# Opening norm inverted before it is spread, substitution steps moved ahead of the first own tile, own tiles copied out by ScalarE

**Trace summary.** The page is one execution under the profiler, slowest core; times in us unless marked ns, Lnnn a source line. Parts: engine busy times, 40 slices in busy tenths (PEclk is TensorE's granted clock), DMA queues, the critical chain, the costliest instruction groups (busy, mean ns, idle before and its releaser), DMA issues.

```text
span 1159.6 us, 16143 instructions; the slowest of 8 cores (1148.5 to 1159.6 us)
## 1 busy us (share of the span) xinstructions
PE 1099.7 (95%) x6472; PEld 904.9 (78%) x6472; DVE 698.5 (60%) x969; ACT 419.1 (36%) x541; POOL 54.5 (5%) x64
## 2 busy tenths in 40 slices
PE   3889999999999999899999999999998899999997
PEld 1667888888888888688888888767777899888785
DVE  4997675766776765524324253525858764656887
ACT  4333223313331322222021144354563234337666
POOL 0000000000000000000000023000011200110000
PEclk9899999999999999899999999999999899989999
DMA  7012222232313223842141212110035553699980
GB/s 233 19 55 73 96 87 70 76 109 73 110 73 109 76 70 117 242 167 91 37 163 55 75 44 64 42 38 17 5 74 142 134 130 75 193 344 314 342 329 19
DMA packets 56030, 132.85 MB, mean 115 GB/s; under 512 B 29035, under 2 KB 31083, under 8 KB 50708
## 3 DMA queue, kind: packets, MB, share of 16 engines
q1 hardware_dynamic: 53296, 124.14, 33.5%
q10 hardware_dynamic: 2660, 7.67, 2.5%
HBM read 116.59 MB, written 15.20 MB: 114 GB/s over the span
## 4 chain that ended last, share of the span: by engine, by line
PE 78%; DVE 11%; ACT 4%; issue 3%; DMA 3%; SPq 1%; POOL 0%; DVEq 0%; ACTq 0%
PE psum L1071 18%; PE psum L1072 18%; PE psum L1073 18%; PE psum L1067 16%; PE psum L1062 2%; PE psum L1064 2%; PE psum L1063 2%; DVE sub_t L2295 1%; DVE sub_x L2299 1%; DMA up_full<-in_ffn_up 1%; ACT high_slot L1895 1%; DMA xl_scr<-sub_n 1%; DVE low_slot L2460 1%; DVE xs L2083 1%; DMA x_low<-xl_scr 1%
## 5 line engine op out<-in xcount | busy, mean ns | idle before, releaser
L1071 PE MATMUL psum<-b_high,up_high 128*128 128x512 f32 x616 | 242.7, 394 | 9.5 <-DVE up_low L2133 3.7
L1072 PE MATMUL psum<-b_low,up_high 128*128 128x512 f32 x616 | 242.0, 393 | 0.0
L1073 PE MATMUL psum<-b_high,up_low 128*128 128x512 f32 x616 | 241.9, 393 | 0.0
L1071 PEld LDWEIGHTS psum<-b_high,up_high 128*128 128x128 f32 x616 | 117.0, 190 | 36.3 <-issue 7.5
L1071 PE MATMUL psum<-unit_high,down_high 128*128 128x512 f32 x352 | 138.1, 392 | 5.1 <-DVE down_low L2168 5.1
L1616 ACT ACTIVATE up_high<-up_full 128x1024 fp32r<-128x1024 f32 (+1 forms) x66 | 76.8, 1194 | 179.6 <-DVE up_full L2127 137.4
L1072 PE MATMUL psum<-unit_low,down_high 128*128 128x512 f32 x352 | 137.9, 392 | 0.0
L1073 PE MATMUL psum<-unit_high,down_low 128*128 128x512 f32 x352 | 137.7, 391 | 0.0
L1073 PEld LDWEIGHTS psum<-b_high,up_low 128*128 128x128 f32 x616 | 117.0, 190 | 24.9
L1072 PEld LDWEIGHTS psum<-b_low,up_high 128*128 128x128 f32 x616 | 117.1, 190 | 24.3
L2133 DVE TENSOR_TENSOR up_low<-up_full,up_high 128x1024 fp32r<-128x1024 f32 (+1 forms) x66 | 90.4, 1398 | 3.4 <-ACT up_high L1616 1.0
(11 more groups left out here) (321 smaller groups left out, 1635.2 us busy)
## 6 DMA issues: line engine op xcount, KB each, us to landing
slot<-in_tail SPq DMA_DIRECT2D x17, 2048.0 KB, 14.5
up_full<-in_ffn_up SPq DMA_DIRECT2D x44, 512.0 KB, 3.9
unit_full<-hid_scr SPq DMA_DIRECT2D x11, 1024.0 KB, 7.8
hid_scr<-stage SPq DMA_DIRECT2D x10, 1024.0 KB, 3.9
down_full<-in_ffn_w SPq DMA_DIRECT2D x16, 512.0 KB, 5.4
raw<-in_w_in ACTq DMA_DIRECT2D x13, 512.0 KB, 5.0
raw<-in_w_in SPq DMA_DIRECT2D x9, 512.0 KB, 4.0
xs<-in_xT SPq DMA_DIRECT2D x8, 512.0 KB, 13.3
```

Source lines behind the costliest of these rows:

```text
L1071: pe.matmul(acc, weights_high, high, start=first, stop=False)
L1072: pe.matmul(acc, weights_high, low, start=False, stop=False)
L1073: return pe.matmul(acc, weights_low, high, start=False, stop=last)
```

**Timings so far.**

- time, median of 3 runs: 1159.76 us (1157.99 to 1238.54)
- profiled execution: time, span of its slowest core: 1161.42 us, 1159.6 us
- spans of the 8 cores: 1148.5 to 1159.6 us
- TensorE matmuls busy: 1099.7 us (95%)
- VectorE busy: 698.5 us (60%)
- ScalarE busy: 419.1 us (36%)
- share of the chain that ended last: PE 78%, DVE 11%, ACT 4%, issue 3%, DMA 3%

**Computes.**

```python
D_MODEL = 1024
SEQ = 1024
...
def rms_norm(x, g):
    xf = x.astype(jnp.float32)
    y = xf * lax.rsqrt(jnp.mean(xf * xf, axis=-1, keepdims=True) + RMS_EPS)
    return (y * g.astype(jnp.float32)).astype(x.dtype)
...
        h = h + 0.5 * swiglu(rms_norm(h, norm_ffn1[i]), ffn1_w1[i], ffn1_w3[i], ffn1_w2[i])
        n = rms_norm(h, norm_mix[i])
        z = n @ w_in[i]
        y_rwkv = rwkv7_group(z[..., :RWKV_COLS], shift_mu[i], ...
...
    def step(S, inp):
        r_t, d_t, k_t, v_t, kk_t, a_t = inp
        sa = jnp.einsum('bhvk,bhk->bhv', S, -kk_t)
        S = (S * d_t[:, :, None, :]
             + sa[..., None] * (kk_t * a_t)[:, :, None, :]
             + v_t[..., None] * k_t[:, :, None, :])
        y_t = jnp.einsum('bhvk,bhk->bhv', S, r_t)
        return S, y_t
```

**Change tried.**

- Opening. ScalarE takes the root of the mean square on one partition alone (x_root). TensorE turns it to one column for each 128 positions (turn_root: 4 products), VectorE inverts 128x4 values in place of 128x512, and TensorE spreads the inverse back over the partitions (spread_x: 4 products with the identity); VectorE scales x with it out of PSUM. The first root is taken ahead of two of the splits of weights, the first inversion ahead of three of them, and the second half's spread stands behind the first product.
- Substitution. sub_in and the first 8 of the 31 steps of the first batch stand ahead of own tile 0; the rest is merged with the steps around it at 1.7 in place of 2.6 for each. The transposing copy at its head (sub_in) goes from VectorE to ScalarE.
- Own tiles. Their input a_own is scaled by the inverse root beforehand (keep: 8 operations of 128x129 in place of one of 128x1032), and the tiles are copied out of PSUM by ScalarE without a factor.

```diff
--- before.py
+++ after.py
@@ -141,11 +141,11 @@
...
     steps += [turned[0], pbk[half + 1], cum[half + 2], gram[0], grams[half], pbk[half + 2], cum[half + 3], values[0],
-              grams[half + 1], pbk[half + 3], own_tiles[0], turned[1], grams[half + 2], gram[1], grams[half + 3], ("sub_load", 1)]
+              grams[half + 1], pbk[half + 3], *sub[0][:9], own_tiles[0], turned[1], grams[half + 2], gram[1], grams[half + 3], ("sub_load", 1)]
     early = [p_turned[1], own_tiles[1], values[1]]
...
         early += [turned[c], gram[c], own_tiles[c], p_turned[c], values[c]]
-    steps += merge(early, sub[0], 2.6)
+    steps += merge(early, sub[0][9:], 1.7)
     steps += [("place", c) for c in range(half)]
...
@@ -402,7 +402,8 @@
...
                            for name, dt in (("up_low", F32R), ("up_full", F32)))
-        x_rs = place_at("x_rs", 32, [P, 2, NB], F32)
+        x_root = place_at("x_root", 32, [P, 2, NB], F32)
+        x_rs = place_at("x_rs", 36, [P, 2, NB // P], F32)
         x_sq = [place_at(f"x_sq{i}", kb, [P, 4, NB], F32) for i, kb in enumerate((40, 56, 96, 196))]
...
@@ -524,7 +525,7 @@
...
 
-        x_in = {k: sem(f"x_{k}") for k in ("scaled", "sum", "high", "low")}
+        x_in = {k: sem(f"x_{k}") for k in ("scaled", "sum", "high", "low", "rstd")}
         up_loaded = [[sem(f"up_loaded{w}{f}") for f in range(2)] for w in range(2)]
...
@@ -1091,6 +1092,20 @@
...
 
+            def turn_root(h):
+
+                pe.wait_ge(norm["rooted"], h + 1)
+                for b in range(NB // P):
+                    done = mm(psum[:, h, b:b + 1], x_root[0:1, h, b * P:(b + 1) * P], ones[0:1, :])
+                done.then_inc(x_in["rstd"], 1)
+
+            def spread_x(h):
+
+                pe.wait_ge(norm["inverted"], h + 1)
+                for b in range(NB // P):
+                    done = mm(psum[:, 4 + h, b * P:(b + 1) * P], x_rs[:, h, b:b + 1].to_broadcast([P, P]), ident[:])
+                done.then_inc(x_in["rstd"], 1)
+
             def up_product(v, p):
...
@@ -1556,9 +1571,14 @@
...
             pe.wait_ge(made, 8)
-            for h in range(HALVES):
-                mean_squares(h)
-            for v, p in UP_ORDER:
+            mean_squares(0)
+            turn_root(0)
+            spread_x(0)
+            mean_squares(1)
+            turn_root(1)
+            up_product(*UP_ORDER[0])
+            spread_x(1)
+            for v, p in UP_ORDER[1:]:
                 up_product(v, p)
...
@@ -1622,7 +1642,7 @@
...
                 act.wait_ge(norm["spread"], h + 1)
-                act.activation(x_rs[:, h, :], psum[:, 4 + h, :], ACT.Sqrt, bias=rms_eps[:]).then_inc(norm["rooted"], 1)
+                act.activation(x_root[0:1, h, :], psum[0:1, 4 + h, :], ACT.Sqrt, bias=rms_eps[0:1, :]).then_inc(norm["rooted"], 1)
 
...
@@ -1852,6 +1872,20 @@
...
                 drain(key, y_out[:, k, :], take(key)[:, 0:C])
+
+            def sub_in(h):
+                act.wait_ge(sub_loaded, 16 * (h + 1))
+                when(act, m["sub_step"], h * 2 * (SUB - 1))
+                act.activation(sub_u[:], sub_n[h][:].rearrange("p i j -> p j i"), ACT.Copy).then_inc(m["sub_turned"], 1)
+
+            def own_tile(n):
+                width, key = C + 1 if n < 5 else C, (("own", n), 0)
+                if n == 0:
+                    act.wait_ge(m["ends"], 2 * CHUNKS)
+                    act.wait_ge(m["kp"], KR * HALVES)
+                    last = (("w", OWN), 0)
+                    act.wait_ge(drained(last), nth(last))
+                drain(key, z_own[:, n, 0:width], take(key)[:, 0:width])
 
...
@@ -1973,12 +2007,11 @@
...
                 square_x(0, q)
-            for piece in range(3):
+            high_up(1, 0)
+            root_x(0)
+            for piece in (1, 2):
                 high_up(1, piece)
-            for q in range(2):
-                square_x(1, q)
-            root_x(0)
-            for q in range(2, X_PARTS):
+            for q in range(X_PARTS):
                 square_x(1, q)
...
@@ -2037,7 +2070,7 @@
...
             parts = {"win": win, "keep": keep, "tanh": tanh, "a": rate, "ksq": key_squares, "knorm": key_root,
-                     "kp": rate_part, "w": decay, "N": copy_gram,
+                     "sub_in": sub_in, "own": own_tile, "kp": rate_part, "w": decay, "N": copy_gram,
                      "cum": decay_exps, "nat": copy_natural, "Mv": copy_key_values, "pnat": copy_p,
...
@@ -2074,14 +2107,14 @@
...
             def invert_x(h):
-                dve.wait_ge(norm["rooted"], h + 1)
-                dve.reciprocal(x_rs[:, h, :], x_rs[:, h, :]).then_inc(norm["inverted"], 1)
+                dve.wait_ge(x_in["rstd"], 2 * h + 1)
+                dve.reciprocal(x_rs[:, h, :], psum[:, h, 0:NB // P]).then_inc(norm["inverted"], 1)
 
...
 
-                dve.wait_ge(norm["inverted"], h + 1)
+                dve.wait_ge(x_in["rstd"], 2 * h + 2)
                 dve.scalar_tensor_tensor(out=xs[:, k, half(h)], in0=xs[:, k, half(h)], scalar=vec("norm_ffn1", k),
-                                         in1=x_rs[:, h, :], op0=ALU.mult, op1=ALU.mult).then_inc(x_in["scaled"], 1)
+                                         in1=psum[:, 4 + h, :], op0=ALU.mult, op1=ALU.mult).then_inc(x_in["scaled"], 1)
 
...
@@ -2227,10 +2260,11 @@
...
             def keep():
-                g = VECTORS["norm_mix"]
-                dve.tensor_tensor(a_own[:], hT[:, :, T - C - 1:T],
-                                  vecs[:, g:g + KD].unsqueeze(2).to_broadcast([P, KD, C + 1]),
-                                  ALU.mult).then_inc(m["own_kept"], 1)
+                dve.wait_ge(norm["inverted"], 2 * HALVES)
+                for k in range(KD):
+                    done = dve.scalar_tensor_tensor(out=a_own[:, k, :], in0=hT[:, k, T - C - 1:T], scalar=vec("norm_mix", k),
+                                                    in1=rs[:, 1, NB - C - 1:NB], op0=ALU.mult, op1=ALU.mult)
+                done.then_inc(m["own_kept"], 1)
 
...
@@ -2281,8 +2315,6 @@
...
             def sub_in(h):
-                dve.wait_ge(sub_loaded, 16 * (h + 1))
-                dve.tensor_copy(sub_u[:], sub_n[h][:].rearrange("p i j -> p j i")).then_inc(m["sub_turned"], 1)
                 dve.wait_ge(m["sub_turned"], h + 1)
...
@@ -2346,18 +2378,6 @@
...
                                       by_parity(gv[:], e), ALU.add).then_inc(drained(key), 1)
-
-            def own_tile(n):
-                width, first = (C + 1, 0) if n < 5 else (C, 1)
-                key = (("own", n), 0)
-                if n == 0:
-
-                    dve.wait_ge(m["ends"], 2 * CHUNKS)
-                    dve.wait_ge(m["kp"], KR * HALVES)
-                    last = (("w", OWN), 0)
-                    dve.wait_ge(drained(last), nth(last))
-                dve.tensor_tensor(z_own[:, n, 0:width], take(key)[:, 0:width],
-                                  rs[:, 1, NB - C - 1 + first:NB - C - 1 + first + width], ALU.mult).then_inc(drained(key), 1)
 
...
@@ -2504,10 +2524,10 @@
...
             up_sums(1)
+            dve.wait_ge(vecs_ready, 16)
+            invert_x(0)
             for piece in range(3):
                 low_up(1, piece)
-            dve.wait_ge(vecs_ready, 16)
-            invert_x(0)
             for k in range(HK + 2):
...
@@ -2589,7 +2609,7 @@
...
                      "sub": sub, "sub_out": sub_out, "wsplit": low_win, "X32b": merge_32, "X64b": merge_64, "Ra": from_state,
-                     "AB": added_parts, "S": next_state, "own": own_tile,
+                     "AB": added_parts, "S": next_state,
                      "own_gate": bonus, "own_q": own_gram, "sgu_v": normalize_v, "sgu_mix": gate_mixed,
...
```

**Estimate beforehand.** TensorE, busy 95% of the span, was taken as the bound, so only its idle places pay: 2.1 us in the opening and 7 in mixing, from 1159.8 us, gave about 1150.5 us, range 1145.5 to 1157.

**After the run.** Faster: a run takes 0.6% less time than it did.

The change made the kernel a little faster: 1151.25 us in place of 1159.91 us (medians of 6 executions each), a ratio of 0.994 with a 95% interval of 0.9913 to 0.9968. The profiled execution took 1153.91 us, and its slowest core, core 6, spanned 1152.1 us. "The median core" is the median of these cores of one trace, "the mean core" the mean span of these cores over all executions.

A forecast was written before the change was run, and what follows sets the result against it.

The forecast's parts named there:

- the opening at 2.1 us: Opening: the second half's scaling starts near 44 us instead of 46.3, and about 2.1 us is kept down the chain.
- the mixing stage at 7 us: Mixing: x_low comes about 7 us earlier, TensorE's idle falls by about 7 us, and this stays in the time.
- The first product's start: Opening: TensorE's turn needs the second half's root, so the product starts near 37.8 us, 2.0 us earlier and not 4.
- The credit for the inverse: Opening: short inverse replaces a 3.35 us reciprocal, but scaling waits for its spread to near 44 us; 2.1 us kept.
- The substitution's end: Mixing: it sets x_low; starting about 5 us earlier, with copy (about 1 us) and four own tiles (0.3 us each) moved.
- x_low would come about 7 us earlier: Mixing: x_low, the substitution's result, for which TensorE waits 2.5 us, follows the substitution's end and comes about 7 us earlier.
- 7 of 8.2 us of idle: Mixing: TensorE idles 5.0 us of 890 to 900 and 3.2 us of 910 to 918; about 7 us of this goes.
- The own tiles: Mixing: four own tiles of 0.3 us each go from VectorE to ScalarE, part of x_low's 7 us.
- The way to be slower: ScalarE, in order, waits for substitution input and own tiles, delaying copies for TensorE; two 3 us waits give about 1164 us.

**Why the forecast time came out right and its parts did not.**

The main cause of the measured gain is the opening, where VectorE's queue became about 5 us shorter. With the opening alone the kernel's ratio was 0.9948, with the whole change 0.994. The opening alone took 5.8 us off the mean core, and the mixing stage alone put 1.2 us on.

- *The time.* 1150.5 us was forecast within 1145.5 to 1157, and 1151.25 us was measured (the two terms, 2.1 and 7 from 1159.8 us, add up to 1150.7). That the time came out is luck. Both terms were mis-sized, in opposite directions: the opening at 2.1 us, where the last product with the up weights (up product) came 5.3 us earlier, and the mixing stage at 7 us, where the end of the second batch of substitution moved by 0.4 us and the input projection gave 1.1 us back. By these stages the sum is 5.3 - 1.1 + 0.4 = 4.6 us. Even the 0.4 us is no more than traces differ: two kernels with the old mixing stage, the opening alone and the kernel with products of no use in the opening, ended that batch 83.7 us behind the projection, as the changed kernel did (84.1 us in the one trace before). The rest of the fall in the medians of the device time, which is that of the slowest core, is not traced to the change: five cores of the one trace before had a late stall of about 6 us, and a kernel with the same old mixing stage had none.
- *The first product's start was right, and the wrong thing to measure.* The prediction said that TensorE's turn of the second root would hold the first product to 2.0 us earlier; in the median core it came at 38.0 us in place of 40.4 us, 2.4 us earlier. But that start does not set the stage's end. VectorE's queue does: it holds the scalings, the splits of the scaled input into a low part (b_low) and then the splits of the next weights (up_low), and TensorE's last wait in the up products is 2.3 us for up_low. That wait ended at 92.0 us in the median core before and at 87.1 us after. The first b_low split moved by 3.7 us, the third by 4.5 and the last by 5.0 us (from 73.2 to 68.2 us).
- *The credit for the inverse was cut down for a wait that hardly came.* The prediction had the second half's scaling wait for its spread behind the first product to near 44 us, and so kept 2.1 us. In the median core the scaling started at 42.5 us in place of 46.9 us, 4.4 us earlier, and on five of eight cores VectorE did not wait for the spread at all; on the other three it waited 0.3 to 0.8 us.
- *The clock was no cause in the opening.* With the old opening and TensorE kept busy by products of no use, the time lost to a low clock fell from 6.8 to 3.4 us, as in the changed kernel, and the last up product still came at 471.1 us (471.4 before). The Trainium skill, "TensorE: Matmul & The Clock Gate", section "What's actually happening", says that the array runs at 1.2 GHz when it has been idle and at 2.4 GHz when it has been busy; the granted clocks of 0.50 and 1.00 agree. That a faster clock buys nothing ahead of a wait is what the run adds.
- *The substitution's end moved by 4.0 us and not by 7.* The prediction summed an earlier start (5 us), a transposing copy gone to ScalarE (1 us) and four own tiles gone (0.3 us each). The first step did start 4.5 us earlier behind the input projection. But the steps need the copy (sub_u, made from sub_n), so that it left VectorE's busy time and not the chain. Core 0, the copy before, then the copy and the first step after:

```profile
873.92 1.07 DVE L2285 COPY sub_u<-sub_n 128x1024 f32<-128x1024 f32 x1
```
```profile
864.06 2.02 ACT L1879 ACTIVATE sub_u<-sub_n 128x1024 f32<-128x1024 f32 x1
866.12 0.19 DVE L2327 TENSOR_TENSOR sub_t<-sub_u,sub_x 128x31 f32<-128x31 f32 x1 [3.22 <-ACT sub_u L1879]
```

  ScalarE took 2.0 us for it in place of 1.1 us, and VectorE stood 3.2 us in front of the first step on every core, though the data had landed 6 to 9 us before the copy began. From the first step to the batch's end it took 27.0 us in place of 26.3 us: the own tiles were gone, and one more pair of mask operations (mq, 1.3 us) stood between the steps.
- *And x_low did not follow.* The prediction said that x_low would come about 7 us earlier. The batch goes by DMA through a scratch and comes back as x_low, and this way took longer: on core 0 14.1 us in place of 12.3 us from the store's issue to the landing of the last block that TensorE waited for, in the median core 14.2 in place of 12.6 us. TensorE had waited 0.6 us for it on core 0; now it waited 5.0 us and came out with its clock halved. The chain of waits of core 0, before and then after, in start us, us and what:

```profile
910.91 4.16 DMA x_low<-xl_scr
915.08 0.14 issue
915.21 0.69 PE psum L1067 x31
915.90 1.46 PE psum L1203 x12
```
```profile
904.23 4.47 DMA x_low<-xl_scr
908.70 0.14 issue
908.84 1.06 PE psum L1068 x32
909.90 2.75 PE psum L1218 x12
```

  The same products took 3.8 us in place of 2.15 us. 4.0 less 1.8 less 1.7 leaves 0.5 us, and 0.4 us was measured in the median core. When the gap ahead of x_low was filled with products of no use, the clock stayed full, and the second batch ended 2.6 us earlier.
- *The idle moved; it did not fall.* The prediction took 7 of 8.2 us of idle as gained. It read them on the slowest core, which waited 2.5 us for x_low where the median core waited 0.9 us. In the median core TensorE was idle for 8.6 us between the input projection and the second batch's end before, and 10.3 us after: the wait for mq became shorter (5.9 to 3.5 us) and that for x_low longer (to 5.1 us). The time lost to the clock there fell from 5.1 to 3.4 us, so that the two together stayed at 13.7 us.
- *A cost was left out.* The scaled a_own takes eight operations of 0.35 us in place of one of 1.2 us, and TensorE waited for the copies rates_keys of ScalarE 1.3 us in place of 0.4 us in that stage. With the own tiles and a_own put back alone, the input projection was 1.1 us shorter again, and that wait was 0.3 to 0.4 us.
- *The own tiles were mispriced.* The prediction counted them as 0.3 us each of VectorE's time. With them put back on VectorE and the early start kept, the first batch ended 46.2 us behind the input projection, as late as before the change (46.0 us) and 4.2 us later than with the tiles on ScalarE: VectorE waits 3.5 us for TensorE at the first own tile. Most of their worth is that wait, and without their move the early start brings nothing. The whole kernel showed neither: with the tiles put back the mean core took 0.9 us less, which is within the error.
- *The way to be slower did not come as told.* The prediction feared that copies for TensorE would queue behind waits on ScalarE. In the substitution none did in a wait that shows; what ScalarE's queue delayed was VectorE (4.4 us of waits for sub_u on core 0).

What the short inverse is worth can be read by shape: 3.35 us for 128x512 against 0.69 us for an addition or subtraction of that shape, and 0.18 us for 128x4. The Trainium skill, "VectorE: DVE Perf Modes", section "First, the fixed hardware budget", says that the reciprocal is an iterative divide with a repeat count of 8; the trace agrees that it is a costly operation, at about five times the cost for each element. Most of the gain is in front of the first b_low split (3.7 of 5.0 us): the first reciprocal, 3.2 us shorter, and a wait of 0.8 us for the root that stood in front of it. The second is worth about 1 us, as VectorE then waits 1.9 us for ScalarE's half of the split on most cores.

Left open: what stalled TensorE behind the second batch on five cores of the one trace before; how the opening's gain divides between the short inverse and the new order, which no run took apart; why the way through the scratch became longer; and how far the mixing stage's change is above or below nothing. Its own run says 1.2 us slower with a standard error of 0.6 us, and the gap between the two series of the whole change, 2.4 us, is larger than that.

**What to carry to other kernels.**

Price a change in a chain by the last wait of the stage, not by the start of the first consumer. A constant distance between two events over all cores shows that they are on one chain; which link binds is shown by the last wait ahead of the stage's end (here for up_low, 379.6 us before the last up product in most cores). When a producer is moved earlier, ask what its consumer's engine will do meanwhile; if it runs out of work and waits, part of the gain goes to its clock. An operation moved to another engine leaves the chain only if nothing on the chain needs its result. A move of small operations off an in-order engine is worth the waits that stand in front of them: here 3.5 us in front of a tile of 0.3 us.

**What the runs showed of the hardware.**

In a wait of 5.0 us TensorE's clock fell to 1.2 GHz and stayed there for some us (0.54 and 0.50 in the windows from 906 to 912 us), and filling the wait with 18 small fp32 products kept 2.4 GHz. The root of 512 values on one partition took 0.68 us, the same as on 128 partitions (0.67 us), so only the number of elements in a partition counted. The same transposing copy of 128x1024 fp32 values took 2.0 us on ScalarE and 1.1 us on VectorE.
